# Block inverses by doubling: the second factor turned from the first instead of multiplied out

## What was changed

For b = 16 and 32 the product that gave the correction of `D` (L1357) and the subtraction that applied it (L1401) are gone. In their place TensorE transposes the updated `DT` into PSUM, and ScalarE copies that over `D`. The transpose of step i-2 stands in TensorE's queue behind the second product of step i-1, and ScalarE's copy of it behind the copy of y of step i. The first product of a later step now waits for `D` alone, and the copy of y waits for the `DT` product three steps back in each round.

```diff
-            q.wait_ge(("mt", i), ("D", before(i)), ("DT", before(i)))
+            q.wait_ge(("mt", i), ("D", before(i)))
...
         t.then_inc(*q.did(("ps", "DT", i)))
-        if b < 64:
-            ps = B.take(q, "D", i)
-            for x, m in enumerate(g):
-                t = q.e.matmul(ps[:, x * P:(x + 1) * P], DT[:, m, :], Ys[i % 3][:, x, :], start=True, stop=True)
-            t.then_inc(*q.did(("ps", "D", i)))
+
+    def pe_inverse_turn(q, i):
+        b, g = steps[i]
+        q.wait_ge(("DT", i))
+        ps = B.take(q, "D", i)
+        for x, m in enumerate(g):
+            t = q.e.transpose(ps[:, x * P:(x + 1) * P], DT[:, m, :], ident)
+        t.then_inc(*q.did(("ps", "D", i)))
 
     def pe_inverse(q):
...
             if i:
                 pe_inverse_b(q, i - 1)
+            if i >= 2 and steps[i - 2][0] < 64:
+                pe_inverse_turn(q, i - 2)
...
+    def act_inverse_turn(q, i):
+        b, g = steps[i]
+        q.wait_ge(("ps", "D", i))
+        q.e.copy(fl(D, g), B("D", i)).then_inc(*q.did(("D", i)))
+        B.drop(("D", i), ("D", i))
+
     def act_inverse(q):
         for i, (b, g) in enumerate(steps):
             q.wait_ge(("ps", "y", i))
             if i >= 3:
-                q.wait_ge(("ps", "DT", i - 3) if steps[i - 3][0] == 64 else ("ps", "D", i - 3))
+                q.wait_ge(("ps", "DT", i - 3))
             q.e.copy(flat(Ys[i % 3]), B("y", i)).then_inc(*q.did(("y", i)))
             B.drop(("y", i), ("y", i))
+            if i >= 2 and steps[i - 2][0] < 64:
+                act_inverse_turn(q, i - 2)
 
     def dve_inverse_step(q, i):
         b, g = steps[i]
         q.wait_ge(("ps", "DT", i))
-        if b < 64:
-            q.wait_ge(("ps", "D", i))
         q.e.tensor_tensor(fl(DT, g), fl(DT, g), B("DT", i), ALU.subtract).then_inc(*q.did(("DT", i)))
         B.drop(("DT", i), ("DT", i))
-        if b < 64:
-            q.e.tensor_tensor(fl(D, g), fl(D, g), B("D", i), ALU.subtract).then_inc(*q.did(("D", i)))
-            B.drop(("D", i), ("D", i))
```

## What the kernel has to compute

```python
A = jnp.where(tri_strict, jnp.einsum('bhncd,bhnsd->bhncs', kb, k) * decay, 0.0)
eye = jnp.eye(C, dtype=jnp.float32)
Tm = lax.linalg.triangular_solve(A + eye, jnp.broadcast_to(eye, A.shape),
                                 left_side=True, lower=True, unit_diagonal=True)
u = jnp.einsum('bhncs,bhnse->bhnce', Tm, v * beta[..., None])
w = jnp.einsum('bhncs,bhnsd->bhncd', Tm, kb * jnp.exp(gc)[..., None])
```

## The kernel as it stood

| | |
|---|---|
| median of 3 runs | 1821.34 us |
| profiled execution | 1821.09 us, its span 1819.4 us |
| TensorE (PE) busy | 1795.1 us, 99% of the span |
| VectorE (DVE) busy | 1394.1 us, 77% |
| ScalarE (ACT) busy | 1074.9 us, 59% |
| GpSimd (POOL) busy | 121.7 us, 7% |
| the 12 steps in the chain that ended last | about 148.99 to 178.11 us |

### One profiled run, no edit

How to read it: one execution, slowest core, us unless ns; L and a number is a source line. 1 busy time by engine, 2 the same in 40 slices (tenths; PEclk the granted TensorE clock), 3 DMA queues, 4 the chain that set the end, 5 groups by cost and what they waited for, 6 DMA issues and landing times.

```text
span 1819.4 us, 26889 instructions
## 1 busy us (share of the span) xinstructions
PE 1795.1 (99%) x11464; PEld 1612.5 (89%) x11464; DVE 1394.1 (77%) x1643; ACT 1074.9 (59%) x1198; POOL 121.7 (7%) x134
## 2 busy tenths in 40 slices
PE   9999999999999999999999999999999999999997
PEld 8999998999988999998998888888888888888885
DVE  6895487567774567655677899888989898889897
ACT  7752444545544444444346778777777777767774
POOL 1453150000000100000010000000000000000000
PEclk9999999999999999999999999999999999999999
DMA  8341333556555555575453599989998999899993
GB/s 287 115 128 48 93 116 116 174 186 198 186 186 198 190 167 163 186 232 183 141 186 116 187 379 372 373 310 372 357 375 309 377 350 377 308 380 350 376 368 134
DMA packets 260039, 438.91 MB, mean 241 GB/s; under 512 B 10341, under 2 KB 132792, under 8 KB 259784
## 3 DMA queue, kind: packets, MB, share of 16 engines
q1 hardware_dynamic: 259912, 437.11, 69.1%
HBM read 436.04 MB, written 1.05 MB: 240 GB/s over the span
## 4 chain that ended last, share of the span: by engine, by line
PE 91%; DVE 5%; ACT 2%; issue 1%; DMA 0%; SPq 0%; POOL 0%; DVEq 0%; ACTq 0%
PE bank L437 27%; PE bank L435 27%; PE bank L436 27%; DVE ring_r L425 2%; PE bank L3205 1%; PE bank L1807 1%; ACT hi_ring L410 1%; PE bank L3122 1%; PE bank L2485 1%; PE bank L1352 1%; PE bank L1344 1%; DVE arena L923 1%; PE bank L1586 0%; DVE arena L1200 0%; PE bank L3329 0%
## 5 line engine op out<-in xcount | busy, mean ns | idle before, releaser
L425 DVE TENSOR_TENSOR ring_r<-ring,hi_ring 128x2048 fp32r<-128x2048 f32 x402 | 906.7, 2281 | 248.5 <-ACT hi_ring L410 248.4
L410 ACT CAST hi_ring<-ring 128x2048 fp32r<-128x2048 f32 (+1 forms) x404 | 757.5, 1903 | 140.8 <-PE bank L437 140.6
L435 PE MATMUL bank<-hi_ring,arena_r 128*128 128x512 f32 (+1 forms) x1526 | 568.8, 373 | 0.7 <-DVE ring_r L425 0.7
L436 PE MATMUL bank<-ring_r,arena_r 128*128 128x512 f32 (+2 forms) x1534 | 567.7, 370 | 0.0
L437 PE MATMUL bank<-hi_ring,arena_r 128*128 128x512 f32 (+1 forms) x1526 | 566.3, 371 | 0.0
L435 PE MATMUL bank<-ring_r,hi_ring 128*128 128x256 f32 (+1 forms) x1400 | 400.1, 286 | 0.0
L437 PE MATMUL bank<-ring_r 128*128 128x256 f32 (+1 forms) x1400 | 395.6, 283 | 0.0
L436 PE MATMUL bank<-ring_r,hi_ring 128*128 128x256 f32 (+1 forms) x1400 | 395.6, 283 | 0.0
L435 PEld LDWEIGHTS bank<-hi_ring,arena_r 128*128 128x128 f32 x1526 | 286.8, 188 | 52.7 <-DVE ring_r L425 2.4
L436 PEld LDWEIGHTS bank<-ring_r,arena_r 128*128 128x128 f32 (+1 forms) x1534 | 287.9, 188 | 50.9
L437 PEld LDWEIGHTS bank<-hi_ring,arena_r 128*128 128x128 f32 x1526 | 286.9, 188 | 50.2
(11 more groups left out here) (420 smaller groups left out, 1642.9 us busy)
## 6 DMA issues: line engine op xcount, KB each, us to landing
ring<-in_w_gu_moe SPq DMA_DIRECT2D x176, 1024.0 KB, 6.2
ring<-in_w_down_moe SPq DMA_DIRECT2D x88, 1024.0 KB, 5.3
ring<-in_w_in SPq DMA_DIRECT2D x31, 1024.0 KB, 5.4
ring<-in_w_gu_dense SPq DMA_DIRECT2D x22, 1024.0 KB, 5.2
ring<-in_w_up SPq DMA_DIRECT2D x16, 1024.0 KB, 5.5
ring<-in_w_down SPq DMA_DIRECT2D x16, 1024.0 KB, 5.0
ring<-in_w_in_a SPq DMA_DIRECT2D x10, 1024.0 KB, 5.8
ring<-in_w_down_dense SPq DMA_DIRECT2D x10, 1024.0 KB, 5.0
```

What stands on the lines that cost most here:

```text
L410: q.e.copy(hi_ring[:, b:b + m], ring[:, a:a + m]).then_inc(*q.did(("hi", of.tag, i)))
L425: q.e.tensor_tensor(ring_r[:, a:a + m], ring[:, a:a + m], hi_ring[:, b:b + m].bitcast(F32), ALU.subtract).then_inc(*q.did(("lo", of.tag, i)))
L435: q.e.matmul(ps, a[0], b[0], start=first, stop=False)
L436: q.e.matmul(ps, a[0], b[1], start=False, stop=False)
```

## On the chip

New time over old: 0.9977, so close to no change.

The kernel after takes 1817.10 us (median of 17 runs, 1815.01 to 1819.23), the kernel before 1820.84 us (median of 17 runs, 1819.04 to 1823.32). The ratio is 0.9977, 95% interval 0.9971 to 0.9983: it is faster by 3.7 us, 0.2%, and the interval is clear of 1. The predicted range began at 1819.5 us.

What follows compares the result with a forecast made beforehand. The prediction took TensorE to bound the kernel; its work changed by 8 x (0.87 - 0.89) = -0.16 us, with VectorE and ScalarE off the chain and no gaps, giving 1821.2 us, no change, range 1819.5 to 1822.8 us.

Steps and rivals of the forecast that it cites:

- That TensorE bounds this stage: Stretch inside the doubling: TensorE busy 4.00 of 4.00 us at full granted clock, VectorE 1.41 and ScalarE 0.59 us.
- That its work stays the same, 8 x (0.87 - 0.89) = -0.16 us: TensorE: eight products of 0.89 us go, eight groups of transposes at 0.87 us come, priced from L1221.
- That VectorE's removed work and ScalarE's added work do not count: Off the chain: VectorE loses eight subtractions, 5.4 us; ScalarE gains eight copies, 4.7 us; both wait for TensorE.
- That the new order opens no gap: TensorE's queue: about 2.7 us between correcting product and transpose, against 0.69 us of subtraction; about a microsecond or more left.
- The risk named, transposes at about twice a product's time: Transposes on freshly written data cost twice a product or wait as long: 8 x 0.87 us more, 1828 us; slower 0.03.

## Afterwards

### Why the prediction was wrong

The forecast was 1821.2 us and no change; the kernel became 3.7 us faster, 1817.10 us for 1820.84 us.

**The main cause.** A float32 product of 128x128 is two matmul records of TensorE in these traces (0.22 us together), a float32 transpose of 128x128 is one (0.11 us). Eight groups of four products, 0.89 us a group, became eight groups of four transposes, 0.44 us a group, on the engine that is busy without a gap there: 8 x 0.45 = 3.6 us. The stage of the 12 steps went from 29.12 to 25.48 us, 3.64 us less. With ordinary products with the identity in place of the transposes, and nothing else changed, the kernel took 1820.22 us and the stage 29.13 us. With every transpose made twice it took 1820.46 us, and the stage 3.49 us more than with one. Why a transpose stands as one record and a product as two is not shown by any of these runs.

**That TensorE bounds this stage: right.** It was busy 4.00 of 4.00 us in a stretch inside the stage before and after, and a shift of work on it by about 3.5 us moved the time by 3.7, 3.1 and 3.4 us in three comparisons: products to transposes, transposes back to products, and transposes made twice.

**That its work stays the same, 8 x (0.87 - 0.89) = -0.16 us: wrong, and this is the step that failed.** The price of a transposed group was read from an existing row, 0.87 us for "L1221 x8" in the chain. The program calls the function that issues four transposes twice in a row at that point, and the view merges records that follow each other on one line. So x8 was eight transposes, two groups, and 0.87 us was twice the price. The text ahead of the prediction had the same mistake, where it says that one float32 transpose stands as two records like a product. The term should have been 8 x (0.44 - 0.89) = -3.6 us, which from the 1821.34 us that the forecast started from gives 1817.7 us. (The median of 17 runs of the kernel before is 1820.84 us; from there it is 1817.2 us.)

The same line's count could have shown it. The kernel before turns 16 matrices at L1221 and the trace has 16 matmul records of that line, while the 32 products of L1357 have 64:

```profile
L1221 PE MATMUL bank<-consts,arena x16: 271/273/477, 142.3 to 148.5; 128*128 128x128 f32 x16
```

The Trainium skill, page "TensorE: Matmul & The Clock Gate", says under "Part 4: PE-mode transpose" that a transpose is a matmul in a mode of its own, with 128x128 taking about 275 ns in one kernel (for bf16); these traces agree for float32, with a median of 273 ns over 32 records. The Trainium skill, same page, section "Terms", calls the mode four times faster for FP32. Against a float32 product the traces here show half the records and half the time, 0.44 for 0.89 us a group of four, and the measurement decides.

**That VectorE's removed work and ScalarE's added work do not count: right.** The subtractions that went were 5.4 us and the copies that came 4.7 us. With both moved but ordinary products in place of the transposes, the stage was 0.01 us from the old one.

**That the new order opens no gap: right.** The chain after runs through products and transposes without a break. The reason given, that TensorE has other work between the update and the transpose that reads it, was right as well, though that work is less than was reckoned (two products and one transpose, 0.89 + 0.89 + 0.44 = 2.2 us, in place of 2.7). With each transpose put right behind the product of its own step, VectorE's subtraction stood in the chain eight times with 0.76 us including the handing over, and the kernel took 1825.41 us.

**The risk named, transposes at about twice a product's time: the wrong way.** They took half of a product's time. The forecast gave a gain of over 0.2% a chance of 0.02, and its range left it out.

### What to carry to other kernels

Before a price is taken from a merged row, divide its count by what the program issues there: x8 can be one group of eight records or two of four, and the same engine, type and shape can have one record an operation or two. Where a kernel needs a matrix and its transpose in float32 and TensorE sets the time, it can be cheaper to turn one result than to multiply out the second, here 0.44 for 0.89 us a group of four. Here it paid only with other TensorE work between the update and the transpose: the same transposes made the kernel slower than before once they followed their own update directly.

### What the runs showed that was not expected

A float32 transpose took 0.11 us of TensorE's order per 128x128, half a float32 product's 0.22 us, although one record lasted as long in both (273 and 275 ns). And a wait cost TensorE more than its length: with each transpose put right behind the product of its own step, a stop of 0.76 us stood ahead of each group of four transposes, and the group then took 0.66 us in the chain in place of 0.44 us. The stage grew by 8.0 us for eight stops, 1.0 us each.
